# Sliding-window attention of the later layers: probabilities divided by their sum in token rows, the sink as one more key column, and the output bank used as operand

### Which function is being tuned?

```python
def sliding_window_attention(q, k, v, sinks):
...
    s = jnp.einsum('bnqkgd,bnskd->bnkgqs', qb, kk) * (D ** -0.5)
...
    s = jnp.where(valid[None, :, None, None], s, -jnp.inf)
    sink = sinks.astype(jnp.float32).reshape(1, 1, KV, G, 1, 1)
    mx = jnp.maximum(jnp.max(s, axis=-1, keepdims=True), sink)
    p = jnp.exp(s - mx)
    denom = jnp.sum(p, axis=-1, keepdims=True) + jnp.exp(sink - mx)
    o = jnp.einsum('bnkgqs,bnskd->bnqkgd', p / denom, vv)
    return o.reshape(B, S, H * D)

def token_mixer(h, w_in, qk_conv_w, qk_conv_b, gate_bias, mh_norm_g, attn_sinks, w_out):
...
    a_out = sliding_window_attention(q, k, v, attn_sinks)
    y = jnp.concatenate([m_out, a_out], axis=-1).astype(h.dtype)
    return y @ w_out
```

### What does the change do?

- The sink is written as an additional column behind the keys of each chunk, so that one reduction gives the negated maximum and the exponential's sum holds the sink.
- A new step "scale", three chunks behind the scores of its pair in the list, multiplies the probabilities of each chunk by the reciprocal of their sum on DVE, ahead of their transposes.
- "back" and "a_turn" are gone: the bank of the value products is copied by ACT to the high operand and the difference is taken by DVE to the low operand, once per token tile ("tile_done", two chunks behind its step).
- The rows of `w_out` for the attention are loaded in another order (two loads of 64 partitions), which matches the operand's layout; the buffers of the operand and of the attention move.

```diff
@@ -209,6 +209,7 @@
         layer_nums = range(stage_sems["spill_x_kept"].num + 1, nums[-1] + 1)
         keys_weighed, states_ready, states_kept = (stage_sems[n] for n in ("ff_weighted", "ff_ready", "ff_taken"))
         first_quarter_used = consts_loaded
+        att_rows_loaded, probs_scaled = eye_loaded, stage_sems["attended"]
         ends_ready = stage_sems["block_used"]
         decay_row_ready, queries_weighed = (stage_sems[n] for n in ("ff_gated", "ff_done"))
         projecting_nums = range(stage_sems[PROJECTING[0]].num, stage_sems[PROJECTING[-1]].num + 1)
...
@@ -322,6 +323,8 @@
                         wait_layer_unit(a, q)
                     if q == Q_AKV:
                         a.wait_ge(gates_loaded, current["l"] * 16 + 16)
+                    if q == Q_OUT:
+                        a.wait_ge(att_rows_loaded, current["l"] * 16 + 32)
                     a.wait_ge(unit_used, current["l"] * LAYER_UNITS + (U_LAYERS + q - 1))
             for part in parts:
                 cols = unit_quarter(q, part)
...
@@ -649,11 +652,13 @@
-            def __init__(self, chunks, mask, q, k, val, masked, probs, turned, res, sinks=None, stats=None,
-                         banks=((2, 3), (4, 5), (6,)), chunks_before=0, tiles_before=0, out_T=None, out_T_kept=None, out_back=None, by_parity=True):
-                self.out_T, self.out_T_kept, self.out_back, self.by_parity = out_T, out_T_kept, out_back, by_parity
+            def __init__(self, chunks, mask, q, k, val, masked, probs, turned, res, stats=None,
+                         banks=((2, 3), (4, 5), (6,)), chunks_before=0, tiles_before=0, out_T=None, out_T_kept=None, out_back=None,
+                         pitch=None, probs_final=None):
+                self.out_T, self.out_T_kept, self.out_back = out_T, out_T_kept, out_back
+                self.pitch, self.probs_final = pitch, probs_final or Z.probs_ready
                 self.n0, self.i0 = chunks_before, tiles_before
-                self.chunks, self.mask, self.q, self.k, self.val, self.sinks = chunks, mask, q, k, val, sinks
+                self.chunks, self.mask, self.q, self.k, self.val = chunks, mask, q, k, val
                 self.masked, self.probs, self.turned, self.res = masked, probs, turned, res
                 self.per_tile = len(chunks) // NT
                 self.score_bank, self.turn_bank, self.mixed_bank = banks
...
@@ -677,13 +682,13 @@
         def attend_turn_pe(pe, A, n):
             i, heads, keys, _ = A.chunks[n]
-            pe.wait_ge(Z.probs_ready, A.n0 + n + 1)
+            pe.wait_ge(A.probs_final, A.n0 + n + 1)
             if A.n0 + n >= 2:
                 pe.wait_ge(Z.probs_kept, A.n0 + n - 1)
             wide = keys[-1][0].stop - keys[0][0].start
             b = 0
             for j in range(len(range(*heads.indices(HEADS)))):
-                at = j * wide
+                at = j * (A.pitch or wide)
                 for _, _, r in keys:
                     at += r.stop - r.start
                     ins = nc.tensor.transpose(ps[0:r.stop, A.turn_bank[n % 2], b * P:(b + 1) * P], A.probs[:, n % 2, at - r.stop:at], ident)
...
@@ -731,8 +736,6 @@
                                     A.mask[:, None, m0:m0 + wide].to_broadcast([P, nh, wide]), ALU.add).then_inc(Z.scores_taken, 1)
             v.wait_ge(Z.scores_taken, A.n0 + n + 1)
             link(nc.vector.tensor_reduce(m, s, AX.X, ALU.max))
-            if A.sinks is not None:
-                link(nc.vector.tensor_tensor(m, m, A.sinks[:, heads], ALU.max))
             nc.vector.tensor_scalar(small[:, 16 + 8 * (n % 2):16 + 8 * (n % 2) + nh], m, -1.0, None, ALU.mult).then_inc(Z.max_ready, 1)
         def attend_keep_dve(v, A, n):
...
@@ -771,11 +774,7 @@
         def attend_mixed_act(a, A, i):
             a.wait_ge(A.out_back, A.i0 + i + 1)
             bank = ps[:, A.mixed_bank[i % len(A.mixed_bank)], :]
-            if A.by_parity:
-                nc.scalar.activation(A.res[:, i, 0:BANK], bank, ACT.Copy).then_inc(Z.mixed_taken, 1)
-            else:
-                nc.scalar.activation(A.res[:, i, 0:BANK].rearrange("p (y c d) -> p c y d", y=2, d=DH),
-                                     bank.rearrange("p (c y d) -> p c y d", y=2, d=DH), ACT.Copy).then_inc(Z.mixed_taken, 1)
+            nc.scalar.activation(A.res[:, i, 0:BANK], bank, ACT.Copy).then_inc(Z.mixed_taken, 1)
         def tile_of_pair(A, p):
...
@@ -2519,9 +2518,10 @@
             phase = lay.at
             assert (NT - 1) * D == 5 * S + NT * 2 * DH
-            masked = lay(2, BANK)
-            probs = lay(2, BANK)
+            masked = lay(2, 2, SPAN + 1)
+            probs = lay(2, 2 * (SPAN + 1))
             turned = lay(2, BANK)
+            assert lay.at <= phase + 7 * S
             lay.at = phase + 4 * 2 * S
             res = lay(NT, BANK + 2 * HEADS)
             top = lay(S)
...
@@ -2534,11 +2534,10 @@
             li, lf = rows[:, 0, 0:S], rows[:, 0, S:]
-            b = Arena(arena, phase + 3 * 2 * S)(S)
-            out_T = Arena(arena, phase + 7 * S)(S)
-
-
-            aT = Arena(arena_r, phase)
+            b = Arena(arena, phase + 7 * S)(S)
+
+
+            aT = Arena(extra_r)
             aT = (aT(4, S), aT(4, S))
             lay = Arena(aqT_to_av)
             part = [lay(D), lay(D), lay(D)]
...
@@ -2580,7 +2579,7 @@
             us = [(None, w[:, :, W_AQ:W_AQ + BANK]), (None, w[:, :, W_AK:W_AK + 4 * DH])]
             us += [(None, w[:, :, n * BANK:(n + 1) * BANK]) for n in (0, 2, 1)]
             wo = of("w_out_2")
-            us += [(None, wo[:, MH * DV:].rearrange("l (p c) n -> p (l c) n", c=4)), (None, wo[:, 0:MH * DV].rearrange("l (c p) n -> p (l c) n", p=DV))]
+            us += [("heads", wo[:, MH * DV:].rearrange("l (y c d) n -> y d (l c) n", y=2, d=DH)), (None, wo[:, 0:MH * DV].rearrange("l (c p) n -> p (l c) n", p=DV))]
             wu = of("w_up_2").rearrange("l (p c) (s n) -> p (l c) s n", c=KC, s=2)
             cols = UP_PAIRS * P
             us += [("up", wu[:, :, :, n * cols:(n + 1) * cols]) for n in range(FB // UP_PAIRS)]
...
@@ -2631,6 +2630,10 @@
             kind, src = layer_units(l)[q]
             if kind == "up":
                 dst = ring[:, layer_slot(q)].rearrange("p (c s n) -> p c s n", c=KC, s=2)
+            elif kind == "heads":
+                dst = ring[:, layer_slot(q)].rearrange("p (c n) -> p c n", n=D)
+                sp.dma_start(dst[FIRST_HALF], src[0]).then_inc(att_rows_loaded, 16)
+                dst, src = dst[SECOND_HALF], src[1]
             else:
                 n = src.shape[1] * src.shape[2]
                 home = xnT.rearrange("p c t -> p (c t)") if q == 0 and l else ring[:, layer_slot(q)]
...
@@ -2749,19 +2752,16 @@
                                 yield "values", p - 2
                             if 1 <= p <= W:
                                 yield "turn", p - 1
-                            if 2 <= p <= W and tile_of_pair(window, p - 2) is not None:
-                                yield "back", tile_of_pair(window, p - 2)
                             if p < W:
                                 yield "scores", p
-                        if off == 2 and p == W + 1:
-                            yield "back", NT - 1
-                        if n == len(J.order) - 1 and c in (2, 5):
-                            yield "a_turn", 2 * (c // 3)
-                            yield "a_turn", 2 * (c // 3) + 1
+                        if off == 2 and 2 <= p <= W + 1 and tile_of_pair(window, p - 2) is not None:
+                            yield "tile_done", tile_of_pair(window, p - 2)
+                        if off == 3 and 0 <= p < W:
+                            yield "scale", p
                         chunk += 1
                 if 1 <= n <= 2 * NT - 1:
                     yield "rot", n - 1
-            assert first + apart * (W + 1) + 2 < chunk
+            assert first + apart * (W + 1) + 3 < chunk
         def rot_pe(pe, m):
             pe.wait_ge(Z.roped, m + 1)
...
@@ -2839,15 +2839,6 @@
                         attend_turn_pe(pe, window, n)
                 elif what == "values":
                     attend_pair_values_pe(pe, window, k)
-                elif what == "back":
-                    attend_back_pe(pe, window, k)
-                elif what == "a_turn":
-                    pe.wait_ge(Z.attended, k + 1)
-                    if k >= 2:
-                        pe.wait_ge(Z.out_low, k - 1)
-                    for c in range(4):
-                        ins = nc.tensor.transpose(ps[:, 2 + k % 2, c * P:(c + 1) * P], Y.res[:, k, 0:BANK].rearrange("k (p c) -> k c p", c=4)[:, c, :], ident)
-                    ins.then_inc(Z.out_turned, 1)
         def rope_tile_dve(v, n):
             cos = table("cos_nat").rearrange("p (i d) -> p i d", i=NT)
...
@@ -2923,18 +2914,15 @@
                     gate_rows_dve(v, link, k)
                 elif what == "scores":
                     for n in (2 * k, 2 * k + 1):
-                        attend_mask_dve(v, link, window, n)
```

(102 more changed lines are left out.)

### What did one profiled run look like?

The page is one execution under the profiler, slowest core; times in us unless marked ns, Lnnn a source line. Parts: engine busy times, 40 slices in busy tenths (PEclk is TensorE's granted clock), DMA queues, the critical chain, the costliest instruction groups (busy, mean ns, idle before and its releaser), DMA issues.

```text
span 2767.8 us, 36753 instructions
## 1 busy us (share of the span) xinstructions
PE 2611.3 (94%) x14332; PEld 1851.6 (67%) x14332; DVE 1219.5 (44%) x2420; ACT 880.0 (32%) x1671; POOL 853.0 (31%) x1166
## 2 busy tenths in 40 slices
PE   9999999999988888888888899999999999999999
PEld 7888777888433333333333367788888887888887
DVE  6433745225643333333333357553441565644422
ACT  4433335322211111111111144553332446433332
POOL 5343434552000000000000043345555435345554
PEclk9999999999999999999999999999999999999999
DMA  4233122336999999999999951122332221123322
GB/s 163 75 105 105 67 76 77 104 122 253 414 428 427 429 428 428 428 429 429 428 429 427 426 184 68 43 92 92 95 115 94 90 100 61 62 91 107 106 92 76
DMA packets 128151, 571.99 MB, mean 207 GB/s; under 512 B 11152, under 2 KB 58640, under 8 KB 102928
## 3 DMA queue, kind: packets, MB, share of 16 engines
q1 hardware_dynamic: 122768, 560.82, 51.0%
q10 hardware_dynamic: 5248, 9.32, 1.1%
HBM read 565.86 MB, written 4.26 MB: 206 GB/s over the span
## 4 chain that ended last, share of the span: by engine, by line
PE 68%; DMA 23%; DVE 5%; ACT 2%; issue 1%; POOL 1%; SPq 0%; ACTq 0%; POOLq 0%; DVEq 0%
PE ps L392 42%; DMA wide<-in_moe_w 17%; PE ps L1577 8%; DMA arena<-in_moe_w 5%; PE ps L2098 4%; PE ps L2077 2%; PE ps L2067 1%; PE ps L2118 1%; PE ps L673 1%; PE ps L708 1%; PE ps L689 1%; PE ps L2084 1%; POOL ring_r L349 1%; PE ps L1353 1%; PE ps L937 0%
## 5 line engine op out<-in xcount | busy, mean ns | idle before, releaser
L349 POOL TENSOR_TENSOR ring_r<-ring,ring_r 128x256 fp32r<-128x256 f32 (+2 forms) x1136 | 834.3, 774 | 1819.2 <-ACT ring_r L332 1819.2
L392 PE MATMUL ps<-xnT_r,ring_r 128*128 128x512 f32 (+1 forms) x1664 | 484.0, 374 | 0.0
L392 PE MATMUL ps<-ring_r,xnT_r 128*128 128x512 f32 (+1 forms) x1296 | 412.5, 389 | 3.0 <-DVE xn_r L3164 2.5
L392 PEld LDWEIGHTS ps<-xnT_r,ring_r 128*128 128x128 f32 x1664 | 304.5, 188 | 56.5 <-issue 1.3
L392 PE MATMUL ps<-ring_r,arena_r 128*128 128x512 f32 x1392 | 325.3, 392 | 0.3 <-POOL ring_r L349 0.3
L392 PE MATMUL ps<-xn_r,ring_r 128*128 128x512 f32 (+1 forms) x832 | 310.2, 373 | 0.0
L332 ACT ACTIVATE ring_r<-ring 128x1024 fp32r<-128x1024 f32 (+2 forms) x284 | 272.0, 1025 | 89.8 <-DMA ring<-in_w_down 67.9
L392 PEld LDWEIGHTS ps<-ring_r,arena_r 128*128 128x128 f32 x1392 | 260.7, 188 | 57.7 <-issue 2.8
L392 PEld LDWEIGHTS ps<-ring_r,xnT_r 128*128 128x128 f32 x1296 | 250.8, 200 | 49.9 <-issue 5.7
L2098 PE MATMUL ps<-wide,arena 128*32 128x512 f32 x752 | 192.4, 658 | 93.4 <-DMA wide<-in_moe_w 93.4
L2098 PEld LDWEIGHTS ps<-wide,arena 128*32 128x32 f32 x752 | 53.3, 118 | 230.7 <-issue 230.7
(11 more groups left out here) (407 smaller groups left out, 3491.0 us busy)
## 6 DMA issues: line engine op xcount, KB each, us to landing
wide<-in_moe_w SPq DMA_DIRECT2D x143, 2048.0 KB, 32.9
arena<-in_moe_w SPq DMA_DIRECT2D x46, 2048.0 KB, 32.9
ring<-in_w_in SPq DMA_DIRECT2D x22, 2048.0 KB, 8.3
ring<-in_w_up SPq DMA_DIRECT2D x20, 2048.0 KB, 8.5
ring<-in_w_down SPq DMA_DIRECT2D x10, 2048.0 KB, 7.7
ring<-in_w_in SPq DMA_DIRECT2D x16, 512.0 KB, 4.8
ring<-in_w_out SPq DMA_DIRECT2D x4, 2048.0 KB, 8.3
ring<-in_w_ret_branch SPq DMA_DIRECT2D x2, 2048.0 KB, 8.7
```

The lines of the kernel that those rows point to most:

```text
L349: ins = nc.gpsimd.tensor_tensor(ring_r[:, q % 2, piece], ring[:, q % 2, piece], ring_r[:, 2 + q % 2, piece].bitcast(F32), ALU.subtract)
L392: ins = nc.tensor.matmul(bank, left, right, start=(start and k == 0), stop=(stop and k == 2))
```

### How fast was the old version?

| quantity | before |
|---|---|
| median of 3 runs | 2770.03 us (2769.05 to 2770.14) |
| profiled execution, span | 2767.8 us |
| PE busy | 2611.3 us (94%) |
| PE weight load busy | 1851.6 us (67%) |
| DVE busy | 1219.5 us (44%) |
| ACT busy | 880.0 us (32%) |
| POOL busy | 853.0 us (31%) |
| chain of waits, PE / DMA / DVE | 68% / 23% / 5% |

### What did the forecast say?

The prediction took PE as the bound: 12 us saved against 26 us of new waits over two layers gave 2784 us, lowered to 2782 us for slack, with a range of 2764 to 2797 us.

### What happened to the run time?

The kernel now needs 0.67% more time.

| quantity | before | after |
|---|---|---|
| median of 4 executions | 2769.54 us (2768.88 to 2770.14) | 2787.66 us (2785.98 to 2791.14) |
| ratio to before | | 1.0067, 95% interval 1.0055 to 1.0079 |
| profiled execution, span | 2767.8 us | 2786.5 us |
| PE busy | 2611.3 us | 2608.7 us |
| DVE busy | 1219.5 us | 1229.0 us |

The account below looks back on a forecast made before the run.

Parts of the forecast that it names:

- the gate rows: DVE held from 1707.60 to 1713.4 us, ahead of a scaling: 4 to 5 us more PE wait a layer.
- The bound: Projection stage of both later layers: PE busy almost without a gap, so removed work and new waits count in full.
- The saving: PE transposes and their waits removed: at most 6.8 us, about 6 us a layer, 12 us for two layers.
- its full sum of 6.8 us: Per layer, 2.6 + 2.0 + 2.2 us: transposes back to token rows, their waits, second transposes; before allowing for overlap.
- The new waits, by place: PE's probability transposes wait for DVE's scaling behind convolution and gate rows: some 13 us a layer, 26 us for two.
- the two narrow steps: Narrow `qk` steps, scaling behind the convolution: 1 us of new PE wait for the two together.
- the two full-width `qk` steps: Scaling behind the convolution, which waits for ACT's first tap: 2 to 4 us of new PE wait for each.
- slowed small operations: Places where small operations are slowed: 1 to 2 us more of PE wait a layer.
- The two ready times: Full-width `qk` step, scaling behind the convolution: the two chunks ready near 1695.2 and 1696.1 us.
- slack: Some new PE waits may overlap slack, so the forecast was lowered from 2784 us to 2782 us.
- The strongest other case: DVE finishes scaling before PE asks, as shortened mask work moves exponentials and convolution forward; only removed PE work counts: 2758 us.

### Why was the prediction right, with one term missing?

The main cause: PE, the bound of this stage, waits for DVE's scaling of the probabilities, because the list puts the scaling behind the convolution and behind the gate rows, and a DVE that works through its list in order cannot use the gap ahead of them. The kernel after took 2787.66 us against 2769.54 us; PE waited 16.3 us for the scaling multiply and 3.5 us for the low operand, and with these two moved ahead in the list, nothing else changed, the kernel took 2764.97 us.

- **The bound.** The prediction took PE as the limit of the stage, so that removed PE work and added waits both count in full. Right: the time from the first score product to the next stage's first product grew by 10.6 and 9.0 us in the two later layers, together 19.6 us, the whole difference.
- **The saving.** It put the removed transposes and their waits at 12 us. Without any division, in the layer in which the clock stayed high, the stretch was 92.70 us before and 89.75 us then, of which 2.51 us were one wait; that is 5.46 us a layer, 10.9 us in all. Right, 1 us too high. One reading in it was wrong: it gave each of the four groups of transposes back to token rows a wait of 0.49 us, 2.0 us a layer, but the kernel before has only two such waits a layer, 0.49 and 0.31 us. With these 0.8 us its full sum of 6.8 us becomes 5.6 us, close to the 5.46 us.
- **The new waits, by place.** It said that the scaling would be late behind the convolution of the `qk` jobs and behind the gate rows. Right in both. In size, in the first later layer: for the two narrow steps it said 1 us and the trace has 1.15 + 0.65 + 0.43 = 2.2 us; for the two full-width `qk` steps it said 2 to 4 us each and the trace has 1.87 and 1.69 us, the second of them not before the turning but before the value products, which waited for the tile's low operand behind the convolution of that step; for the gate rows it said 4 to 5 us and the trace has 3.69 + 0.43 = 4.1 us; the 1 to 2 us for slowed small operations do not show as waits of their own but sit in these, as the scaling multiply of the second narrow step took 0.98 us where that of the first took 0.43 us. The full-width steps were put too high: the prediction counted the scaling of both chunks, but PE went on at 1687.42 us, right behind the first, and the second was scaled by 1688.16 us while PE turned the first. (The two ready times that it gave for such a step, 1695.2 and 1696.1 us, are also about 0.3 us early by its own figures, 1694.5 us and 0.95 us a chunk.) In all 9.9 us a layer instead of 13 us, 19.8 us instead of 26 us.
- **The term that was missing.** PE's clock. Behind the waits of 1.87 and 3.69 us PE ran with a granted clock of 0.66 over 5 us and of 0.57 over 8 us, in part at 1.2 GHz instead of 2.4 GHz, and eight score products took 2.08 us instead of 1.13 us. The growth of the stretch minus the waits plus the saving leaves 10.56 - 9.92 + 5.46 = 6.1 us in the first and 9.01 - 9.85 + 5.46 = 4.6 us in the second layer. The granted clock gives an estimate of how much of this is the clock: 0.34 x 5 us + 0.43 x 8 us = 5.1 us in the first layer and, with 0.66 over 5 us behind each of two waits, 3.4 us in the second. The rest, 2.2 us in all, is not separated. So the sum is +19.8 us of waits and +10.7 us of slow clock and rest, less 10.9 us saved: +19.6 us.
- **How near the forecast came.** The prediction had +26 us and -12 us and took 2 us off for slack. Its waits were 6 us too high and the clock, worth over 8 us, was left out. These two misses have opposite signs, so that the time came out only 5.7 us above the 2782 us is in part luck.
- **The strongest other case.** It was that DVE would finish the scaling before PE asks, for 2758 us. It did not happen in the list as it is. Even with the scaling moved ahead 2765 us was the best: the gate rows then hold up the mask work of the following pair, for a wait of 2.3 us in one layer and 1.8 us in the other, each with a slow stretch behind it. Without any division the kernel took 2765.9 us, with a wait of 2.51 us for the low operand left in each layer, so these runs show no price of a well-placed division.
- **Other causes.** More DVE work in itself is not it: the same work in the other order, at 2764.97 us, takes 22.7 us less. The two smaller loads of the output weights and the moved buffers are not it: the kernel without the division has both and took 2765.9 us. In the other direction, the kernel before with only a reciprocal and a multiply in the scaling's place, behind which the turning waits, took 2806.11 us, 36.6 us more than before, with 23.3 us of waits of PE for the multiply.

The Trainium skill bears on the main step: "PSUM — Partial Sum Buffer", section "Engine vs sequencer instructions", calls the queues of ScalarE, VectorE and GpSimdE "strict FIFO". The trace agrees: with the exponentials done near 1683.4 us and DVE idle until 1684.25 us, the scaling still began at 1686.48 us, behind the convolution.

### What carries over to other kernels?

Work that is added to an engine with idle time is not free: look at what stands ahead of it in that engine's order, when that is released and when the bounding engine asks for the result. Put work on the way to the bounding engine ahead of work that only has to be done some time, and look then at who is pushed back (here the gate rows moved their delay to the next pair). Where the bounding engine is PE, waits may cost more than their length, through the clock behind them: here an estimated 8.5 us of slow clock on 19.8 us of waits. That share is of this kernel; other kernels were not measured.

### What did the runs show of the hardware?

- A wait of PE of 1.8 to 2.5 us was followed by a lower clock in some places and not in others. Behind waits of 1.53 + 0.48 us the score products took 1.14 us; behind 1.84 + 0.48 us they took 2.03 us. Two waits of the same 2.51 us in one execution were followed by value products of 1.97 us in one layer (granted clock 0.57 over the next 4 us) and of 1.10 us in the other (1.00). Thus the length of the wait alone does not decide. The Trainium skill, "TensorE: Matmul & The Clock Gate", section "What's actually happening", says that the activity watch is free-running, so that the point at which the clock rises varies with where in it the first matmul lands. If its fall varies in the same way, that fits the two outcomes for one length; no run here shows it.
- The full-width scaling multiply took 0.69 us at 1687.47 us, with POOL idle, and 1.03 us at 1721.13 us, while POOL was busy (from 1716.90 us on); the narrow one took 0.43 us at 1667.89 us with POOL idle and 0.98 us at 1675.87 us with POOL busy. The reduction to the maximum, which has one SBUF input, took 0.69 us at 1681.73 us with POOL busy and 0.69 us at 1702.92 us with POOL idle. The Trainium skill, "SBUF — State Buffer", section "SBUF: two separate sides", says that a DVE operation with two SBUF inputs and a GpSimd one that reads SBUF hold a shared port pair in turn; these rows agree with it, and no run here took POOL's work away to test it.
